# Seeding the depthwise-convolution accumulators on ScalarE instead of VectorE

## The diff under test

ScalarE writes the first two taps: tap 1 into accumulator 1, once VectorE has read that accumulator for the preceding tile, and tap 0 with the bias into accumulator 0, once the preceding tile's `y` is complete. In program order both stand after the first two products of the preceding step's tile and ahead of the history copy and the weight splits. VectorE begins at tap 2, and adds accumulator 1 to `part` in one operation over 574 columns, not in two of 512 and 32. The accumulators, packed across three banks before, lie in banks 4-5 and 6-7. As bank 7 is one of the mean's, one statistics matmul of TensorE is moved behind the wait for the last `y`.

```diff
+def dve_steps(j):
+    return tap_split(j)[0] - 2 + 1
...
-        acc = [flat[:, 4 * 512 + CCOLS * i:4 * 512 + CCOLS * i + CCOLS] for i in range(2)]
+        acc = [flat[:, (4 + 2 * i) * 512:(4 + 2 * i) * 512 + CCOLS] for i in range(2)]
...
+            def acc_init(j, w):
+                act.wait_ge(v_done, j + 1)
+                act.wait_ge(state_put, j + 1)
+                if j:
+                    if w == 1:
+                        act.wait_ge(tap_done, sum(dve_steps(i) for i in range(j)))
+                    else:
+                        act.wait_ge(y_ready, j)
+                tap = vecs[:, V_DW + WIDTH * j + w:V_DW + WIDTH * j + w + 1]
+                src = v[:, j % 2, w:w + CCOLS]
+                if w == 1:
+                    ins = nc.scalar.activation(acc[1], src, ACT.Copy, scale=tap)
+                else:
+                    ins = nc.scalar.activation(acc[0], src, ACT.Identity, bias=vecs[:, V_BDW + j:V_BDW + j + 1], scale=tap)
+                ins.then_inc(acc_set, 1)
...
                 products(0, 1)
+                if c >= 1:
+                    acc_init(c, 1)
+                    acc_init(c, 0)
                 if j < KD:
                     if j >= 2:
                         act.wait_ge(y_ready, j - 1)
...
                     nc.scalar.activation(sig[:], joined((3 * j) % 2), ACT.Sigmoid).then_inc(sig_done, 1)
+                if j == 0:
+                    acc_init(0, 1)
+                    acc_init(0, 0)
...
-                for w in range(taps):
+                for w in range(2, taps):
...
-                    dst = acc[w % 2]
+                    dst = acc[(w + 1) % 2]
...
-                    if w == 0:
-                        ins = nc.vector.tensor_scalar(dst, src, tap, vecs[:, V_BDW + j:V_BDW + j + 1], ALU.mult, ALU.add)
-                    elif w == 1:
-                        ins = nc.vector.tensor_scalar(dst, src, tap, None, ALU.mult)
+                    if w < 4:
+                        dve.wait_ge(acc_set, 2 * j + w - 1)
                     else:
                         dve.wait_ge(tap_done, taps_issued - 1)
...
-                finish((rest[:, 0:SEQ], rest[:, SEQ + HIST:CCOLS]), acc[1], rest).then_inc(tap_done, 1)
+                nc.vector.tensor_tensor(rest, acc[1], rest, ALU.add).then_inc(tap_done, 1)
...
+            pe.wait_ge(y_ready, KD)
             ysum(YMEAN[0], ysums[:, 0, blk(0)], True)
-            pe.wait_ge(y_ready, KD)
             ysum(YMEAN[0], y[:, KD - 1, blk(0)], False).then_inc(ymean_done, 1)
```

More of the change, by code:

```diff
@@ L294, in build @@
             sem("sig_done"), sem("z_evac"), sem("prod_done"), sem("ysq_done"), sem("gate_done"))
-        state_put, fold_done = sem("state_put"), sem("fold_done")
+        state_put, fold_done, acc_set = sem("state_put"), sem("fold_done"), sem("acc_set")
         diag_done = sem("diag_done")
@@ L953, in _ @@
                     dve.wait_ge(y_ready, j)
-                for w in range(taps):
+                for w in range(2, taps):
                     if w == taps - GLU_AHEAD and not last:
                         glu(j + 1)
-                    dst = acc[w % 2]
+                    dst = acc[(w + 1) % 2]
                     src = v[:, j % 2, w:w + CCOLS]
                     tap = vecs[:, V_DW + WIDTH * j + w:V_DW + WIDTH * j + w + 1]
-                    if w == 0:
-                        ins = nc.vector.tensor_scalar(dst, src, tap, vecs[:, V_BDW + j:V_BDW + j + 1], ALU.mult, ALU.add)
-                    elif w == 1:
-                        ins = nc.vector.tensor_scalar(dst, src, tap, None, ALU.mult)
+                    if w < 4:
+                        dve.wait_ge(acc_set, 2 * j + w - 1)
                     else:
                         dve.wait_ge(tap_done, taps_issued - 1)
-                        ins = nc.vector.scalar_tensor_tensor(out=dst, in0=src, scalar=tap, in1=dst,
-                                                             op0=ALU.mult, op1=ALU.add)
-                    ins.then_inc(tap_done, 1)
+                    nc.vector.scalar_tensor_tensor(out=dst, in0=src, scalar=tap, in1=dst,
+                                                   op0=ALU.mult, op1=ALU.add).then_inc(tap_done, 1)
                     taps_issued += 1
```

## What the kernel has to compute

```python
a, gl, z = jnp.split(u @ w_in, 3, axis=-1)
v = a * jax.nn.sigmoid(gl)
vp = jnp.concatenate([buf.astype(v.dtype), v], axis=1)
y = lax.conv_general_dilated(vp, w_dw[:, None, :].astype(vp.dtype), window_strides=(1,),
                             padding='VALID', dimension_numbers=('NWC', 'WIO', 'NWC'),
                             feature_group_count=CONV_CH) + b_dw
y = jax.nn.silu(layernorm(y, g_ln, b_ln))
```

## The kernel as it stood

| what | before |
|---|---|
| median of 3 runs | 629.91 us (627.64 to 631.85) |
| profiled execution, its span | 630.63 us, 628.9 us |
| mean granted TensorE clock | 0.963 |
| busy: PE, DVE, ACT, POOL | 87%, 71%, 49%, 47% |
| DVE taps, L966, 128x574 | 165 of 814 ns, 120.6 us |
| POOL adds, L1298, 128x574 | 41 of 1326 ns, 54.4 us |
| ACT products, L567, 128x574 | 57 of 766 ns, 42.8 us |
| chain of waits that ended last | PE 45%, DVE 30%, ACT 7%, POOL 7% |
| ends of `y`, tiles 0 to 6 | about 63, 83, 103, 123, 143, 163, 184.5 us |
| PE statistics matmuls, L1488, 128x272, from 193.48 us | 6 in 3.06 us |

### Profiler output for the unedited kernel

How to read it: one execution, slowest core, us unless ns; L and a number is a source line. 1 busy time by engine, 2 the same in 40 slices (tenths; PEclk the granted TensorE clock), 3 DMA queues, 4 the chain that set the end, 5 groups by cost and what they waited for, 6 DMA issues and landing times.

```text
span 628.9 us, 10842 instructions
## 1 busy us (share of the span) xinstructions
PE 545.2 (87%) x4044; PEld 496.0 (79%) x4044; DVE 443.5 (71%) x855; ACT 305.6 (49%) x730; POOL 296.0 (47%) x271
## 2 busy tenths in 40 slices
PE   0699999998984599988999998898999999679981
PEld 0599999988953589988999997677777777379980
DVE  4887999999986966887668022766868867850065
ACT  5454565365645872664335334354454545343230
POOL 3449878898894670573739622002111112214033
PEclk9999999999996699999999998999999999969996
DMA  7233133221420320331124321120020131101012
GB/s 240 82 104 91 54 101 91 79 83 58 136 86 1 100 63 1 99 117 35 51 84 118 95 86 42 24 79 2 16 88 2 22 116 48 45 14 47 1 61 81
DMA packets 31397, 43.17 MB, mean 69 GB/s; under 512 B 5840, under 2 KB 21744, under 8 KB 31344
## 3 DMA queue, kind: packets, MB, share of 16 engines
q1 hardware_dynamic: 31344, 42.47, 22.8%
HBM read 37.25 MB, written 3.10 MB: 64 GB/s over the span
## 4 chain that ended last, share of the span: by engine, by line
PE 45%; DVE 30%; ACT 7%; POOL 7%; issue 5%; SPq 3%; DMA 3%; DVEq 0%; ACTq 0%; POOLq 0%
PE ps L428 11%; PE ps L430 11%; PE ps L429 11%; DVE ps L966 10%; PE ps L1647 3%; PE ps L1688 2%; POOL part L1298 2%; DVE probs L1219 2%; PE ps L1668 2%; ACT probs L796 2%; SPq L491 2%; DVE ps L880 1%; POOL rtop_lo L419 1%; POOL rlow_lo L419 1%; DVE y L863 1%
## 5 line engine op out<-in xcount | busy, mean ns | idle before, releaser
L419 POOL TENSOR_TENSOR rlow_lo<-stage,rlow_hi 128x384 fp32r<-128x384 f32 (+2 forms) x88 | 100.0, 1146 | 218.2 <-ACT rlow_hi L413 218.2
L428 PE MATMUL ps<-act_hi,rlow_hi 128*128 128x272 f32 (+1 forms) x368 | 110.6, 300 | 22.2 <-POOL act_lo L1351 9.6
L966 DVE SCALAR_TENSOR_TENSOR ps<-v,vecs,ps 128x574 f32<-128x574 f32 x165 | 120.6, 814 | 0.0
L428 PE MATMUL ps<-act_hi,rtop_hi 128*128 128x272 f32 x384 | 112.0, 292 | 3.6 <-DVE v L937 2.3
L430 PE MATMUL ps<-act_hi,rtop_lo 128*128 128x272 f32 x384 | 111.1, 289 | 0.0
L429 PE MATMUL ps<-act_lo,rtop_hi 128*128 128x272 f32 x384 | 110.5, 288 | 0.0
L430 PE MATMUL ps<-act_hi,rlow_lo 128*128 128x272 f32 (+1 forms) x368 | 107.7, 293 | 0.0
L429 PE MATMUL ps<-act_lo,rlow_hi 128*128 128x272 f32 (+1 forms) x368 | 107.6, 292 | 0.0
L428 PEld LDWEIGHTS ps<-act_hi,rlow_hi 128*128 128x128 f32 (+1 forms) x368 | 70.2, 191 | 25.9 <-POOL act_lo L1351 11.0
L419 POOL TENSOR_TENSOR rtop_lo<-stage,rtop_hi 128x384 fp32r<-128x384 f32 (+1 forms) x56 | 64.5, 1168 | 27.5 <-ACT rtop_hi L413 27.5
L428 PEld LDWEIGHTS ps<-act_hi,rtop_hi 128*128 128x128 f32 x384 | 72.2, 188 | 4.8 <-DVE v L937 2.7
(11 more groups left out here) (180 smaller groups left out, 1247.5 us busy)
## 6 DMA issues: line engine op xcount, KB each, us to landing
stage<-w_in SPq DMA_DIRECT2D x64, 192.0 KB, 2.6
stage<-w_bi SPq DMA_DIRECT2D x24, 256.0 KB, 2.7
stage<-w_ao SPq DMA_DIRECT2D x16, 256.0 KB, 2.8
stage<-w_bo SPq DMA_DIRECT2D x16, 256.0 KB, 2.9
stage<-w_qb SPq DMA_DIRECT2D x16, 192.0 KB, 2.6
xT<-x_t SPq DMA_DIRECT2D x4, 544.0 KB, 5.4
y_out<-xT SPq DMA_DIRECT2D x16, 136.0 KB, 1.8
stage<-w_kb SPq DMA_DIRECT2D x8, 256.0 KB, 2.6
```

The source lines that it names most:

```text
L419: nc.gpsimd.tensor_tensor(l, stage[:, u % STAGES, 0:unit_cols(u)], h.bitcast(F32), ALU.subtract).then_inc(lo_done, 1)
L428: nc.tensor.matmul(out, wh, xh, start=start, stop=False)
L966: ins = nc.vector.scalar_tensor_tensor(out=dst, in0=src, scalar=tap, in1=dst, op0=ALU.mult, op1=ALU.add)
```

## Timing with the edit

New time over old: 1.0075, so slower.

| | before | after |
|---|---|---|
| median | 629.74 us (9 runs, 627.64 to 631.85) | 634.87 us (9 runs, 632.49 to 635.77) |
| ratio | | 1.0075, 95% interval 1.0056 to 1.0095 |
| profiled execution, span | 630.63 us, 628.9 us | 632.49 us, 630.8 us |
| first `v` of tile 0 to last `y` | 160.86 us | 164.12 us |
| last `y` to the first reciprocal behind it | 6.50 us | 6.44 us |

The kernel became 5.1 us slower. The forecast was 630.8 us, no change within 1%. The change did stay within 1%, but the sum had a loss of 0.9 us, and the measured median lies 0.4 us above the upper end of the stated range, 634.5.

What follows compares the result with a forecast made beforehand. VectorE sets the 19.98 us tile, with GpSimd's loop close behind and becoming the longer after the change. Tile gains and losses plus the moved matmul sum to +0.9 us, giving 630.8 us, range 626.5 to 634.5.

Steps and rivals of the forecast that it cites:

- tile 0, set by TensorE: First tile of the convolution: it waits for TensorE and gains nothing.
- tile 1, no running sums yet: Second tile: GpSimd has no running sums yet, so VectorE's lost taps gain 1.3 us.
- tiles 2 to 5, GpSimd's loop takes over: GpSimd's loop becomes the longer at about 20.0 us, VectorE waits for part; no gain, perhaps 0.2 us lost.
- tile 6, already waiting for GpSimd: VectorE waited 1.62 us for GpSimd already, so this tile loses 0.6 us.
- tile 7, third product behind the seeds: ScalarE's third product stands behind the seeds: 0.9 us lost on GpSimd's chain.
- statistics matmul moved behind the last `y`: After the convolution, on TensorE: the moved matmul costs 0.5 us, by 6 in 3.06 us.
- Mechanism: Seed of accumulator 0 behind y, ahead of the splits, about 0.7 us, lengthens GpSimd's loop; VectorE, 1.3 us faster, waits.
- the slack, 0.6 us: In the loop from y through ScalarE's splits and GpSimd's adds to VectorE's part: only 0.6 us to spare.
- The 635 us of a rival: Both seeds, not one, stand behind y: 0.7 us more in each of six tiles, 635 us; no chance given.

Runs made afterwards that it cites:

- second trace of the change: The change itself, unaltered, measured and traced once more on the chip of the other runs, against the kernel before: 634.62 us, ratio 1.0084.

## Looking back

### Why the prediction was right in mechanism and too small in size

The prediction added 0.9 us; the kernel became 5.1 us slower. The main cause: the change put one ScalarE operation, the seed of accumulator 0 (the first tap with the bias, which ScalarE now writes), between the completion of a tile's `y` and the weight splits that start GpSimd's work for the next. That loop, not VectorE's 24 taps alone, bounds the tile. GpSimd's first split moved from 0.75 to 1.59 us after `y`, and VectorE, which finishes earlier now, waits for GpSimd's last add (15.2 us in the convolution, 3.6 before). With the seed issued behind the first two splits, from tile 2 on, and everything else of the change kept, the convolution took 159.25 us, against 164.1 to 164.2 with the change and 160.86 before, and the kernel took 628.22 us against 634.62. So where the seed stands accounts for the whole loss of 3.3 us in the convolution. Behind the release the change is still not shown to be faster than the kernel before, which took 629.96 us on that chip (ratio 0.9984, interval 0.9966 to 1.0002).

Term by term (measured: first trace of the change against that of before):

| step | predicted us | measured us |
|---|---|---|
| tile 0, set by TensorE | 0 | 0.0 |
| tile 1, no running sums yet | -1.3 | +0.27 |
| tiles 2 to 5, GpSimd's loop takes over | about +0.2 | +1.38 |
| tile 6, already waiting for GpSimd | +0.6 | +0.76 |
| tile 7, third product behind the seeds | +0.9 | +0.86 |
| statistics matmul moved behind the last `y` | +0.5 | -0.06 here, +0.04 to +0.89 in four other traces with it moved |

- **Mechanism: right.** The prediction said that VectorE, 1.3 us faster per tile, would end up waiting for GpSimd because the seed lies behind `y` and ahead of the splits. The waits of 1.67 to 1.91 us in each of tiles 2 to 5, and the recovery when the seed was moved, show it.
- **Tiles 2 to 5: too small a term.** The prediction took GpSimd's loop to become the longer one at 20.0 us, hardly over the 19.98 of before. The tiles measured 20.44 and 20.22 us in turn. Two sizes were off. The seed was taken as an ordinary product less its overlap, 0.7 us; with the bias as a second operand per partition it lasts 0.83 us (products 0.77), the next operation starts 0.77 us after its start, and GpSimd's first split came 0.84 us later. And the slack, 0.6 us, was read from tile 5 only: tiles alternate. Before the change `part` started 0.69 us after the end of GpSimd's last add in tile 5, which took 1.23 us, but 0.47 us after it in tile 4, where it took 1.46 us:

```profile
139.37 1.46 POOL L1298 TENSOR_TENSOR part<-prod,part 128x574 f32<-128x574 f32 x1
```

```profile
141.30 0.69 DVE L942 TENSOR_TENSOR part<-ps,part 128x512 f32<-128x512 f32 x1
```

After the change `part` follows the add by 0.10 us, so the slack was 0.59 and 0.37 us. Taken from 0.84, that leaves 0.25 and 0.47 us a tile, and 0.24 and 0.46 were measured.
- **Tile 1: the step that failed.** A gain of 1.3 us was booked since GpSimd has slack there. But on ScalarE the evacuation of the `z` product, which waits for TensorE, stands with two products ahead of the seeds in program order; it started at 63.78 us, the first seed only at 65.63, and VectorE waited 1.96 us for the seeds. With the seeds put ahead of the two products the tile took 19.21 us instead of 20.26. So this is a second wait on ScalarE's order, worth 1.6 us against the sum. All of it was not to be had: with the seeds ahead, tile 2 took 0.43 us longer.
- **Tiles 6 and 7: right** within 0.2 us. Tile 6 pays the seed nearly in full since GpSimd set it before (VectorE waited 1.62 us for it); in tile 7 GpSimd waits 1.03 us for the product behind the seeds.
- **Statistics matmul: too small.** Six rows in 3.06 us were read as six matmuls; the kernel issues three there, and the trace counts two instructions for each, so the one moved costs about 0.9 us. The wait for the mean rose from 1.37 us to 2.27 or 2.28 in all five traces with the move. What is left of it at the reciprocal went with TensorE's clock: in the second trace of the change, with a granted clock of 0.50 from 202.8 to 207.0 us as before the change, 0.89 us were left; in the first it stood at 0.50 up to 206.2 and at 1.00 from 206.3 us, the wait for the variance fell from 1.88 to 0.92 us, and nothing was left. The -0.06 of the table is that luck.
- **The 635 us of a rival.** The prediction had 635 us for the case that both seeds stand behind `y`, and 634.87 was measured. The case didn't come about: in tile 5 the seed of accumulator 1 ran from 145.17 to 145.92 us, beside the additions that complete `y` at 145.88, and only the other one stood behind. The number agrees by chance.
- **The rest.** Convolution and statistics make 3.2 to 4.2 us of the 5.1. The second trace of the change, at 634.56 us close to the median, was 3.9 us longer than the trace of before: 0.8 ahead of the first `v`, 3.3 in the convolution, 0.9 up to the reciprocal, and 1.1 less behind it. With the seeds back on VectorE, but the moved matmul and the separate banks kept, the convolution was as before and the kernel still took 632.07 us, ratio 1.0041; with nothing but the one-operation add it took 629.50 us, ratio 1.0015 to the 628.71 of the kernel before on that chip. So a loss of some 2 us goes with the banks or the matmul, or with what they do to TensorE's clock; the matmul accounts for 0.7 us. The mean granted clock of the timed runs was 0.9535 there and 0.9593 in the kernel before. Over the 19 runs of the kernel before, the time fell by 3.3 us for each 0.01 of that clock, which by estimate makes 1.9 us of this difference; over the ten runs of the other kernel it fell by only 1.0 us, which makes 0.6. That the clock makes the rest is plausible and not shown.

The Trainium skill, page "ScalarE: Activation LUTs", under "What ACT_TABLE_LOAD costs", gives 186 ns plus 0.833 ns per column and about 93 ns for each operand per partition: by estimate 757 ns for a product of 574 columns and 850 ns for a seed with scale and bias. The rows agree within 4%, with 766 ns and 0.82 to 0.83 us.

### What to carry to other kernels

Before work is moved off the busiest engine, follow what the receiving engine does between two handshakes: an operation put in front of an instruction that starts another engine's chain lengthens that engine's loop, even if the receiver is half idle (ScalarE was busy 49% of the span). Compare the slack of the second-longest loop with the added operation, over several turns of the loop, and put the operation behind the release rather than ahead of it; here that order was worth 4.9 us in the convolution. On an engine that works in order, look also at what stands ahead and waits for a third engine.

### What was not expected of the hardware

TensorE's moment of speeding up differs between executions of the same prologue. In the kernel before, then in the changed one, the first row is one of the last slow matmuls, the second one of the first faster ones (start us, us):

```profile
21.57 0.43 PE L429 MATMUL ps<-act_lo,rlow_hi 128*128 128x272 f32 x1
...
22.29 0.29 PE L430 MATMUL ps<-act_hi,rlow_lo 128*128 128x272 f32 x1
```

```profile
24.63 0.43 PE L435 MATMUL ps<-act_hi,rlow_lo 128*128 128x272 f32 x1
...
25.70 0.29 PE L434 MATMUL ps<-act_lo,rlow_hi 128*128 128x272 f32 x1
```

The slow ones began every 0.227 us, 1.2 of their 272 columns a nanosecond, the pace of the lower level of TensorE's clock (1.2 GHz); the faster ones began every 0.125 us, 2.2 columns a nanosecond, which goes with the higher level (2.4 GHz). The profile's granted clock reads 1.00 in both stretches (19.30 to 21.80 and 22.00 to 23.50 us before; 19.30 to 24.80 and 25.70 to 26.20 us in the changed kernel), so this rise is seen in the rows alone.

Both streams began at 19.2 to 19.3 us after some 8 us without a matmul. By estimate the later rise is what put the first `v` 1.57 us later in that trace: twelve more matmuls ran slowly, 0.10 us more each, and a pair behind them took 0.27 us more, some 1.5 us. In the second trace of the changed kernel the faster pace began at 23.3 us, and its first `v` lies between, at 38.49 us. Over all seven traces the first `v` came at 37.71 to 38.47 us in the three without seeds on ScalarE and at 38.49 to 39.28 us in the four with them, so a part of the change in this isn't ruled out.

After the last `y` it is the granted clock that differs. In both of the following executions TensorE had just waited 2.1 us for `y`. The statistics took 4.60 us to the reciprocal where the granted clock was 1.00 (199.5 to 201.8 us), with matmuls as

```profile
199.53 0.72 PE L1488 MATMUL ps<-y,ones 128*128 128x272 f32 x2 [2.05 <-DVE y L984]
200.09 0.62 PE L1488 MATMUL ps<-ysums,ones 128*128 128x272 f32 x2
```

and 6.50 us in the kernel before, where it was 0.50 (198.7 to 202.5 us) and such pairs took 1.28 and 1.11 us. So two traces can differ by 2 us in stretches that the change doesn't touch; stretches were compared between their own marks here for that reason.

ScalarE's Identity with a bias ran among Copy, Square and Sigmoid without a table load between those at 37.33 and 193.95 us. The Trainium skill, page "ScalarE: Activation LUTs", under "Table sets: the hidden batching unit", says that identity and copy are in every set; the trace agrees.
